# A float32 two-block model on one core: the rounding of weights to their high parts moves from GpSimd to ScalarE inside a recurrence

### What is the reference?

```python
def step(state, inp):
    r_t, w_t, k_t, v_t, kk_t, a_t = inp
    sk = jnp.einsum('bhvk,bhk->bhv', state, kk_t)
    state = (state * w_t[:, :, None, :]
             - sk[..., None] * (a_t * kk_t)[:, :, None, :]
             + v_t[..., None] * k_t[:, :, None, :])
    return state, jnp.einsum('bhvk,bhk->bhv', state, r_t)
...
p = h @ w_in[l]
ps = token_shift(p[..., :N_SHIFT], mu_shift[l])
z_pool = p[..., N_SHIFT:N_SHIFT + D_POOL]
br_gate = jax.nn.sigmoid(p[..., N_SHIFT + D_POOL:N_IN]).reshape(B, S, 2, D)
y_a, v_first = rwkv7_time_mix(ps, ...)      # holds the recurrence
y_b = multiscale_pool(z_pool, ...)
```

### What does the change do?

ScalarE makes `w_hi` for the chunks of the recurrence of each layer, from the sixth chunk after its first one on to its last one. It does so at fixed places of its own program: ahead of its wait for a job, it rounds all chunks up to five beyond the one that TensorE takes when it closes that job. GpSimd waits for ScalarE's part of these chunks and only takes the difference; for all other chunks it does both, as before.

```diff
--- before.py
+++ after.py
@@ -58,6 +58,7 @@
 PE_BEFORE_SUM = 2
 PE_BEFORE_SPREAD = 4
 FILL_SCORE = (0, 2, 2, 4)
+CAST_LEAD = 5
 FILL_MEAN = (16, 12)
 FILL_POOL = 8
 FILL_CORE = (8, 2, 2, 8)
@@ -286,6 +287,12 @@
         uses_of = {}
         closed = {}
         windows_at = []
+        wkv_from = []
+        closed_at = {}
+
+        def scalar_casts():
+
+            return [s for l in range(len(windows_at)) for s in range(wkv_from[l] + CAST_LEAD + 1, windows_at[l])]
 
         def ada_in_ffn(l, mm):
 
@@ -380,6 +387,7 @@
 
             def close(name):
                 closed[name] = len(closed)
+                closed_at[name] = len(chunks)
                 for s in touched:
                     chunk_end[s] = done(name)
                 touched.clear()
@@ -748,6 +756,7 @@
                           + [((n, l, m), "w_in", l, m0 + m) for m in range(DT) for n, m0 in (("ga", M_GA), ("gb", M_GB))],
                           "lin")
                 fill(FILL_PREP[l])
+                wkv_from.append(len(chunks))
                 for c in range(NCH):
                     wkv_chunk(l, c)
                 windows_at.append(len(chunks))
@@ -1109,8 +1118,22 @@
             side_order = [job for job in closed if jobs[job][0] == "bg"]
             stored = [0]
 
+            casts = scalar_casts()
+            cast_done = [0]
+
+            def casts_before(job):
+
+                while cast_done[0] < len(casts) and casts[cast_done[0]] < closed_at[job] + CAST_LEAD:
+                    s = casts[cast_done[0]]
+                    slot = slice(s % RING * CHUNK, (s % RING + 1) * CHUNK)
+                    act.wait_ge(sem(f"chunk_in{s % RING}"), 16 * (s // RING + 1))
+                    af(w_hi[:, slot, :], raw[:, slot, :], ACT.Copy).then_inc(sem("cast_ready"), 1)
+                    act.wait_ge(sem("cast_ready"), passed("cast_ready", s))
+                    cast_done[0] += 1
+
             def gates_before(job, stage):
 
+                casts_before(job)
                 while stored[0] < len(side_order) and closed[side_order[stored[0]]] < closed[job]:
                     gate = side_order[stored[0]]
                     act.wait_ge(*done(gate))
@@ -2234,6 +2257,7 @@
                 pool.wait_ge(sem("pooled_ready"), passed("pooled_ready", (l, d)))
 
 
+            casts = set(scalar_casts())
             for s in range(len(chunks)):
                 for l in range(DEPTH):
                     for d, win in enumerate(WINDOWS):
@@ -2241,9 +2265,13 @@
                             pool_window(l, d, win)
                 slot = slice(s % RING * CHUNK, (s % RING + 1) * CHUNK)
 
-                pool.wait_ge(sem(f"chunk_in{s % RING}"), 16 * (s // RING + 1))
-                ts(w_hi[:, slot, :], raw[:, slot, :], 1.0, 1.0, ALU.mult, ALU.mult).then_inc(sem("chunk_hi"), 1)
-                pool.wait_ge(sem("chunk_hi"), s + 1)
+                if s in casts:
+                    pool.wait_ge(sem("cast_ready"), count("cast_ready", s))
+                else:
+                    pool.wait_ge(sem(f"chunk_in{s % RING}"), 16 * (s // RING + 1))
+                    ins = ts(w_hi[:, slot, :], raw[:, slot, :], 1.0, 1.0, ALU.mult, ALU.mult)
+                    ins.then_inc(sem("chunk_hi"), 1)
+                    pool.wait_ge(sem("chunk_hi"), passed("chunk_hi"))
                 ins = tt(w_lo[:, slot, :], raw[:, slot, :], w_hi[:, slot, :].bitcast(F32), ALU.subtract)
                 ins.then_inc(sem("chunk_split"), 1)
 
```

### What did one profiled run look like?

One profiled execution on the slowest core, in us unless ns is written; L12 is line 12 of the kernel. 1 busy time (PEld: TensorE's weight loads), 2 busy tenths in 40 slices (PEclk: granted clock), 3 DMA queues, 4 the chain that ended last, 5 costly groups with the idle time before them and its releaser, 6 DMA issues.

```text
span 3909.2 us, 52952 instructions
## 1 busy us (share of the span) xinstructions
PE 3731.4 (95%) x21300; PEld 3022.7 (77%) x21300; DVE 1806.1 (46%) x2338; ACT 851.7 (22%) x1334; POOL 2274.0 (58%) x2218
## 2 busy tenths in 40 slices
PE   5999999999999899999899999999989999999997
PEld 4777678887777678887788677888777876778886
DVE  5643754234744653124443654523454435553235
ACT  3322110004222110003321532000243225220002
POOL 4512768776512767774556356777645463567773
PEclk9999999999999999998999999999989999999999
DMA  4223444342223443332223133333312231323332
GB/s 184 87 83 103 138 143 146 113 151 77 75 82 99 137 146 108 97 97 66 75 73 122 52 102 82 97 97 96 98 50 79 86 103 55 110 82 97 97 97 68
DMA packets 192195, 386.08 MB, mean 99 GB/s; under 512 B 21456, under 2 KB 21584, under 8 KB 190288
## 3 DMA queue, kind: packets, MB, share of 16 engines
q1 hardware_dynamic: 169776, 338.24, 29.1%
q10 hardware_dynamic: 22176, 44.45, 3.2%
HBM read 361.64 MB, written 20.97 MB: 98 GB/s over the span
## 4 chain that ended last, share of the span: by engine, by line
PE 86%; DVE 8%; ACT 4%; DMA 1%; issue 1%; ACTq 0%; SPq 0%; DVEq 0%
PE psum L420 18%; PE psum L421 18%; PE psum L422 18%; PE psum L492 3%; PE psum L494 3%; PE psum L493 3%; PE psum L514 2%; PE psum L981 1%; PE psum L956 1%; PE psum L599 1%; PE psum L611 1%; PE psum L467 1%; PE psum L468 1%; PE psum L469 1%; PE psum L618 1%; PE psum L572 1%
## 5 line engine op out<-in xcount | busy, mean ns | idle before, releaser
L2245 POOL TENSOR_SCALAR w_hi<-raw 128x512 fp32r<-128x512 f32 x1082 | 747.3, 691 | 1493.2 <-DMA raw<-weight_chunks 1489.5
L2247 POOL TENSOR_TENSOR w_lo<-raw,w_hi 128x512 fp32r<-128x512 f32 x1082 | 1491.1, 1378 | 90.3
L420 PE MATMUL psum<-in_hi,w_hi 128*128 128x512 f32 x1920 | 761.6, 397 | 3.8 <-ACT hs L1325 1.3
L421 PE MATMUL psum<-in_lo,w_hi 128*128 128x512 f32 x1920 | 749.3, 390 | 0.0
L422 PE MATMUL psum<-in_hi,w_lo 128*128 128x512 f32 x1920 | 748.8, 390 | 0.0
L420 PEld LDWEIGHTS psum<-in_hi,w_hi 128*128 128x128 f32 x1920 | 361.8, 188 | 91.7 <-issue 11.1
L421 PEld LDWEIGHTS psum<-in_lo,w_hi 128*128 128x128 f32 x1920 | 361.7, 188 | 79.8 <-issue 6.2
L422 PEld LDWEIGHTS psum<-in_hi,w_lo 128*128 128x128 f32 x1920 | 361.6, 188 | 75.7
L492 PE MATMUL psum<-in_hi,w_hi 128*128 128x512 f32 x576 | 255.0, 443 | 0.0
L494 PE MATMUL psum<-in_hi,w_lo 128*128 128x512 f32 x576 | 226.5, 393 | 0.0
L493 PE MATMUL psum<-in_lo,w_hi 128*128 128x512 f32 x576 | 226.4, 393 | 0.0
(11 more groups left out here) (427 smaller groups left out, 6700.4 us busy)
## 6 DMA issues: line engine op xcount, KB each, us to landing
raw<-weight_chunks SPq DMA_DIRECT2D x1082, 256.0 KB, 2.6
ada_col<-ada_slabs SPq DMA_DIRECT2D x80, 512.0 KB, 4.3
spill<-gate_st ACTq DMA_DIRECT2D x56, 256.0 KB, 2.7
ada_at<-ada_slabs SPq DMA_DIRECT2D x8, 1024.0 KB, 15.6
gin<-spill ACTq DMA_DIRECT2D x32, 256.0 KB, 3.4
mgs<-spill ACTq DMA_DIRECT2D x32, 256.0 KB, 3.0
sml<-small ACTq DMA_DIRECT2D x4, 1024.0 KB, 5.2
spill<-nt ACTq DMA_DIRECT2D x16, 256.0 KB, 2.6
```

What stands on the lines that cost most here:

```text
L420: pe.matmul(bank[:], wh, hi[:, i, :], start=(i == 0), stop=False)
L421: pe.matmul(bank[:], wh, lo[:, i, :], start=False, stop=False)
L2245: ts(w_hi[:, slot, :], raw[:, slot, :], 1.0, 1.0, ALU.mult, ALU.mult).then_inc(sem("chunk_hi"), 1)
L2247: ins = tt(w_lo[:, slot, :], raw[:, slot, :], w_hi[:, slot, :].bitcast(F32), ALU.subtract)
```

### How fast was the old version?

| | |
|---|---|
| time before, median of 3 runs | 3910.09 us (3908.43 to 3912.69) |
| profiled execution, its time and its span | 3911.07 us, 3909.2 us |
| mean granted clock of TensorE | 0.975 |
| busy PE (TensorE matmul) | 3731.4 us, 95% |
| busy DVE (VectorE) | 1806.1 us, 46% |
| busy ACT (ScalarE) | 851.7 us, 22% |
| busy POOL (GpSimd) | 2274.0 us, 58% |
| GpSimd rounds a chunk (L2245, 1082 times) | 691 ns each |
| GpSimd takes the difference (L2247, 1082 times) | 1378 ns each |
| a copy of 128x512 with a function on ScalarE (L1325) | 598 ns each |

### What happened to the run time?

Change in run time: -0.28%.

The changed kernel takes 3899.47 us (median of 8 runs, 3892.74 to 3903.73) against 3909.73 us (median of 8 runs, 3907.97 to 3912.69) for the kernel before: a ratio of 0.9972, 95% interval 0.9962 to 0.9983, or about 10.3 us less. The profiled execution spans 3897.7 us, 11.5 us less than before.

The account below looks back on a forecast made before the run. TensorE was taken to bound the kernel, also inside the recurrence. Freed mask chains (7.5 us) plus two avoided clock drops (3.4 us) gave 10.9 us less, so 3899 us, 8 times in 10 between 3891 and 3905.

Parts of the forecast that it names:

- VectorE's mask chain: Start of each of eight recurrence steps: TensorE stands still only there, 17.0 us in all, about 2.1 us a step.
- GpSimd's split of a landing chunk: Beside the mask chain: it slows VectorE's L1866 and L1868; uncontended, the chain would be about 1.25 us shorter.
- How many steps are freed: Recurrence: three steps of each layer freed, the last not; 6 x 1.25 = 7.5 us saved of 17.0 us.
- The clock: After the mask chain waits: two of four clock drops avoided, about 1.7 us each, 3.4 us.
- the predicted sum of 10.9 us: Whole kernel: 7.5 us from freed chains plus 3.4 us from the clock, so about 3899 us.
- gaps of 3 to 6 us: ScalarE in the recurrence: its gaps there take the 28 moved roundings, 0.60 us each.
- exposed casts: ScalarE's queue ahead of recurrence copies: all 28 exposed, 17 us less 7.5 us gained, about 3919 us; slower 0.04.

### Why was the prediction right, and where a step was off?

**What bounds the stretch.** It was predicted that TensorE stands still in the recurrence only where it waits for VectorE's mask chain (the masks ahead of the inverse's first matmuls, L1866 and L1868 of the kernel before, L1889 and L1891 of the changed one), 17.0 us in eight steps, and that GpSimd's split of a landing chunk makes this chain long. That is the main cause of the outcome, and it is shown both ways. The change took that wait from 17.0 to 9.5 us. With GpSimd made to wait for the end of the chain, and no rounding moved at all, the wait fell to 7.0 us and the kernel took 3894.02 us, 0.40% less than before (interval 0.25 to 0.55%); the change gave 0.28% (0.17 to 0.38%), and the two intervals overlap. With all 28 roundings on ScalarE but GpSimd's differences put into the chain in six of the eight steps, the wait was 21.0 us and the kernel took 3914.47 us, 0.10% more than before. So the time came from when GpSimd works, and not from what it was relieved of; ScalarE's part of the change serves as the signal that holds GpSimd back.

**How the two engines disturb each other.** In the fourth step of layer 1, where the changed kernel still has the collision, the timeline shows (start us, duration us)

```profile
...
1201.83 1.70 DVE L1889 TENSOR_TENSOR mt<-units,kst 64x512 f32<-64x512 f32 x2
...
1202.07 0.92 POOL L2272 TENSOR_SCALAR w_hi<-raw 128x512 fp32r<-128x512 f32 x1 [9.96 <-DMA raw<-weight_chunks]
...
1203.08 1.58 POOL L2275 TENSOR_TENSOR w_lo<-raw,w_hi 128x512 fp32r<-128x512 f32 x1
...
1203.57 1.64 DVE L1891 TENSOR_TENSOR mt<-kst,mt 128x512 f32<-128x512 f32 x1
...
```

The difference on GpSimd ends at 1203.08 + 1.58 = 1204.66 us, and VectorE's operation at 1203.57 + 1.64 = 1205.21 us, 0.55 us later, though it had begun 1.09 us before GpSimd's end and needs 0.69 us alone. It stood nearly still for as long as GpSimd worked. The Trainium skill, page "SBUF — State Buffer", section "Who interferes with whom", says that a VectorE instruction with two inputs in SBUF contends with a GpSimd instruction that reads SBUF; its section "Summary: rules for kernel authors" says that the second to issue blocks until the first is through. The trace agrees, but for the 0.14 us that VectorE seems to have done ahead of the block. One operation earlier GpSimd was the second: its difference began at 1203.08 us, while VectorE's L1889 still ran, and ended 1.13 us after that operation's end at 1203.53 us, where it takes 1.26 us alone. The trace also agrees on the other side of that rule, by which a VectorE instruction with at most one input in SBUF, outside the modes that use both of its ports, does not contend: the multiplications with their other input in PSUM took 0.690 to 0.694 us in all 64 cases of the kernel before, 6 of them beside a GpSimd instruction, and in all 64 of the changed kernel, 9 of them beside one.

**How many steps are freed.** Six of eight were predicted, at 1.25 us each, 7.5 us in all. The trace shows just that: six waits of 0.8 to 0.9 us, two of 2.1 and 2.2 us, and 17.0 - 9.5 = 7.5 us. The two left are the fourth steps, whose landing chunk lies beyond the moved range. With the range five chunks longer those waits also fell to 0.9 us, to 6.9 us in all, and the kernel took 3891.91 us.

**The clock.** It was predicted that two half-clock stretches after these waits, worth 1.7 us each, would go. The net was two, but not as counted: after the waits of the first and second step of layer 0 and the second step of layer 1 the granted clock was 1.00 where it had been 0.57 to 0.66, three stretches; the fourth step of layer 1, whose wait was as long as before, fell from 1.00 to 0.66. Whether a wait of some 2 us costs the clock was not the same from case to case: of the eight steps before, four kept the full clock. The size of the term holds: where GpSimd was held back in all eight steps, no wait was followed by the half clock, and an estimate of 10.0 us less of waiting (17.0 - 7.0) and the four half-clock stretches of the kernel before at 1.7 us each makes 16.8 us, beside 16.6 us measured. Its count does not follow from the number of freed steps, so the predicted sum of 10.9 us lies as near to the 10.3 us of the medians as it does partly by luck. Elsewhere smaller differences remain, such as TensorE's wait for VectorE in the output projections (L1816, 15.4 us before; L1839, 12.9 us after), which no run here ties to the change.

**The room on ScalarE.** The prediction counted gaps of 3 to 6 us and took the casts as hidden, at 0.60 us each; they took 0.63 us. That they are hidden held nearly for the change as made: no matmul waits for the copy that follows two of the casts, and the wait of weight loads for it, which overlap with matmuls, grew only from 2.9 to 5.4 us in all. But the gap behind the inverse's copy is full: two casts end 0.07 us before that copy begins. With each rounding done twice the copy came late, TensorE waited 6.7 us for it, and the kernel took 3908.60 us, against 3910.59 us for the kernel before beside it, so nearly the whole gain was lost, of which the 6.7 us are the larger part and the rest is not traced. The prediction named exposed casts as the strongest way to a slower kernel; the margin against it was smaller than the gaps of 3 to 6 us suggested.

### What carries over to other kernels?

Where VectorE has a short chain on the critical path, look in the timeline for GpSimd instructions beside it and compare each operation's duration there with the same operation alone; if they differ, hold GpSimd back with a wait on the end of the chain before moving any work. Count ahead which of the loop's steps the hold covers, from the chunk that lands in each. Work put into another engine's gaps is only free gap by gap: read the narrowest gap, not the usual one.

### What did the hardware show that was not expected?

An operation of VectorE with both inputs in SBUF loses nearly the whole time that the GpSimd instruction beside it still runs: begun 1.09 us before the end of a difference, it took 0.95 us longer than alone. Where two differences in a row were put beside the mask chain, 3.45 us long together, the two halves of the first mask operation took 2.38 us in place of 1.41 us and the next operation 1.64 us in place of 0.69 us. GpSimd loses too, where it begins while such an operation runs: its difference took 1.26 us alone and 1.58 us there. And waits of TensorE of the same 2.1 us were followed by the half clock in four of the eight steps before and by the full clock in the other four; none of the waits of 0.9 us or less in the mask chain of the changed kernel was followed by the half clock.
